# Float32 matmuls for the paired chunks, diagonal scaling of x, an earlier convolution and layer norm, and six raw slots with three split slots

## The chip, the cores and the metric

The kernel runs on the 8 cores of one Trainium2 chip. Each core computes 128 of the 1024 tokens and reads all weights. The metric is the device time in microseconds of the slowest core.

## The reference

One layer of a block with three parallel branches, batch 1, 1024 tokens, width 1024, memory of 256 rows, all in float32:

```
u = rmsnorm(x) ; proj = u @ w_in   -> b_a c_a x_a z_a | val gate z_b | q z_x | g_a g_b g_x
y_a = (silu(z_a) * b_a * dwconv3(c_a * x_a)) @ w_out_a
y_b = (silu(z_b) * silu(layernorm(dwconv31(val * sigmoid(gate)) + bias))) @ w_out_b
y_x = (silu(z_x) * softmax(q k^T / 16) v) @ w_out_x ;  k, v = rmsnorm(mem) @ w_kv   (4 heads)
x   = x + (sig(g_a) y_a + sig(g_b) y_b + sig(g_x) y_x) @ w_o ;  out = rmsnorm(x)
```

The convolutions are causal and depthwise, so each core also needs the 30 tokens ahead of its own (the halo).

## The kernel before

Weights come as a stream of 72 chunks of 1 MB (128 partitions x 2048 float32), in `CHUNK_ORDER`: `gate` and `val` in turns (chunks 0 to 7), `g_a`, `k`, `v` (8 to 19), `c_a` and `x_a` in turns (20 to 27), `z_a`, `b_a`, `z_b`, `q`, `z_x` (28 to 47), `out_a` and `g_x` in turns, `g_b` mixed with `out_x`, `out_b`, and `o`. One queue, SP, issues all transfers in order. A chunk lands in one of `RAW_SLOTS` = 4 raw slots (two more open late, `LATE_SLOTS`).

Matmuls are done in split form: ScalarE rounds a chunk to `w_hi` (line 532, in `round_to`), VectorE makes `w_lo` = raw - `w_hi` (line 770, in `split_to`), and PE adds hi x hi, lo x hi and hi x lo in the rounded format fp32r. There are `SPLIT_SLOTS` = 4 pairs of slots; rounding chunk m waits until PE is done with the one four split chunks before. A raw slot is free when its `w_lo` is done. `out_a` and `out_x` (`WHOLE`) are not split: PE multiplies the raw float32 chunk (line 1081).

`gate`, `val`, `c_a`, `x_a` are computed with the weights stationary, so that tokens lie along the free axis. `pair_chunk` issues for each of 8 input blocks and 2 output blocks one matmul of `w_hi` with hi and lo parts of u side by side (line 1107, 316 or 260 columns) and one of `w_lo` with the hi part (line 1109, 158 or 130). VectorE and ScalarE then add the two halves and multiply.

Before that, x and the halo are normalized: Square and Sqrt on ScalarE, the halo's squares and a reciprocal on VectorE, `xn_own` = x * rstd * norm_gain (line 800), the same for the halo (line 805); norm_gain is a 512 KB broadcast. PE transposes them (lines 1162, 1163) after `WARM_UP` = 22 matmuls of ones (line 1154); ScalarE and VectorE split the result into hi and lo. The memory rows go the same way (Square line 576, scaling line 829, `turn_mem` line 1179, split).

The 31-tap convolution of branch B is spread over the chunks by `PER_CHUNK`: behind each round ScalarE multiplies so many blocks by a tap (line 518), behind each split VectorE adds eight products at once (line 743) and computes blocks of its own taps (line 759). 23 taps are ScalarE's, 8 VectorE's; the work starts at chunk 11 and ends with `g_b`. The layer norm (lines 965 to 978 on VectorE, 692 to 701 on ScalarE, two matmuls with ones on PE) comes in the stretch of `g_b` and `out_x`, ahead of `out_b`. In every queue the order of the program is the order of the work: `tile_ready` first rounds (or splits) some chunks ahead and then waits for PE.

Of the kernel before, what the change touches and what calls it, by code (L numbers as in the profile page):

```python
# [15 lines left out]
P = 128  # L16
D = 1024
S = 1024
MEM = 256
# [25 lines left out]
RAW_SLOTS = 4  # L45
SPLIT_SLOTS = 4
# [16 lines left out]

def tiles(*kinds):
    return [(kind, n, h) for kind in kinds for n, h in HALVES]
# [5 lines left out]
CHUNK_ORDER = (in_turns("gate", "val") + tiles("g_a", "k", "v") + in_turns("c_a", "x_a")  # L71
# [8 lines left out]
WHOLE = ("out_a", "out_x")  # L80
# [51 lines left out]
WARM_UP = 22  # L132
# [13 lines left out]
def build(nc, x_own, x_halo, mem, weights, params, norm_g, mem_norm_g, final_g, out):  # L146
# [3 lines left out]
    with ctx:  # L150
# [32 lines left out]
        u_parts = sbuf("u_parts", [P, KB, 2 * WIN], F32R)  # L183
        u_hi = u_parts[:, :, 0:WIN]
        u_lo = u_parts[:, :, WIN:2 * WIN]
        glu = sbuf("glu", [P, KB, WIN])
        conv_b = sbuf("conv_b", [P, KB, TOK])
        merged = sbuf("merged", [P, D])
        tap_products = sbuf("tap_products", [P, 2, KB, TOK], at=place[0])
        raw_after_taps = sbuf("raw_after_taps", [P, CHUNK])  # L190
# [3 lines left out]
        xn_own = sbuf("xn_own", [P, D], at=at)  # L194
        xn_halo = sbuf("xn_halo", [P, D], at=at + block_bytes)
# [7 lines left out]
        c_sum = sbuf("c_sum", [P, PAIR, WIN_A], at=after_cx + 2 * block_bytes)  # L203
        c_low = sbuf("c_low", [P, PAIR, WIN_A], at=after_cx + 2 * block_bytes + aligned(PAIR * WIN_A * 4))
        x_sum = sbuf("x_sum", [P, PAIR, WIN_A], at=after_cx + 2 * block_bytes + 2 * aligned(PAIR * WIN_A * 4))
# [5 lines left out]
        at = region(6 * block_bytes)  # L211
        mem_rows = sbuf("mem_rows", [P, MB, D], at=at)
        norm_gain = sbuf("norm_gain", [P, D], at=at + 2 * block_bytes)
        mem_gain = sbuf("mem_gain", [P, D], at=at + 3 * block_bytes)
        halo_rows = sbuf("halo_rows", [P, D], at=at + 4 * block_bytes)
        gate_low = sbuf("gate_low", [P, PAIR, WIN], at=at + 5 * block_bytes)
        gate = sbuf("gate", [P, PAIR, WIN], at=at + 5 * block_bytes + aligned(PAIR * WIN * 4))
        val = sbuf("val", [P, PAIR, WIN], at=at + 5 * block_bytes + 2 * aligned(PAIR * WIN * 4))
# [5 lines left out]
        silu_z_b = sbuf("silu_z_b", [P, D], at=at + 5 * block_bytes)  # L224
# [10 lines left out]
        ln_work = sbuf("ln_work", [P, KB, TOK], at=at)  # L235
# [7 lines left out]
        ln_std = sbuf("ln_std", [P, TOK], at=at + 7 * block_bytes)  # L243
        ln_rstd = sbuf("ln_rstd", [P, TOK], at=at + 7 * block_bytes + TOK * 4)
        ln_sum = sbuf("ln_sum", [P, TOK], at=at + 7 * block_bytes + 2 * TOK * 4)
        ln_square_sum = sbuf("ln_square_sum", [P, TOK], at=at + 7 * block_bytes + 3 * TOK * 4)
# [41 lines left out]
        def pair_banks(kind, j):  # L288

            turn_of = 2 * j + {"gate": 0, "val": 1, "c_a": 1, "x_a": 2}[kind]  # L290
            return slice(turn_of % 3 * 2, turn_of % 3 * 2 + 2)
# [37 lines left out]
        first_half_hi = sem("first_half_hi")  # L329
        first_half_lo = sem("first_half_lo")  # L330
# [10 lines left out]
        mem_gain_loaded = sem("mem_gain_loaded")  # L341
# [8 lines left out]
        x_scaled = sem("x_scaled")  # L350
        x_turned = sem("x_turned")
        u_hi_done = sem("u_hi_done")
# [14 lines left out]
        gate_low_done = sem("gate_low_done")  # L367
        gate_summed = sem("gate_summed")
        gate_done = sem("gate_done")
        val_low_done = sem("val_low_done")  # L370
        val_summed = sem("val_summed")
# [21 lines left out]
        c_low_done = sem("c_low_done")  # L393
        c_summed = sem("c_summed")
        x_low_done = sem("x_low_done")
        x_summed = sem("x_summed")
# [50 lines left out]
        def _(sp):  # L447
            def load(c):
                slot, before, _ = RAW_PLACES[c]
                if before in SPLIT_AT:  # L450

                    sp.wait_ge(lo_done, SPLIT_AT[before] + 1)
                elif before is not None:

                    sp.wait_ge(chunk_done, before + 1)
                elif slot == RAW_SLOTS:

                    sp.wait_ge(b_turned, 2)
                elif slot > RAW_SLOTS:

                    sp.wait_ge(tap_added, ACT_TAPS - 1)
# [4 lines left out]
            sp.dma_start(norm_gain[:], norm_g.to_broadcast([P, D])).then_inc(gain_loaded, 16)  # L466
# [31 lines left out]
        def _(act):  # L498
# [37 lines left out]
            def tile_ready(kind, n, ahead=3):  # L536
# [3 lines left out]
            def pair_ready(kind, j, ahead=3):  # L540
# [23 lines left out]
            for f in range(2):  # L564
                u_round(f)
# [818 lines left out]
```

## Time and profile before

| | us |
|---|---|
| median of 3 runs (lowest, highest) | 300.41 (299.71, 302.3) |
| span of the profiled execution, core 3 | 302.8 |
| spans of the 8 cores in it | 292.9 to 302.8 |
| PE busy | 282.7 |
| VectorE busy | 244.8 |
| ScalarE busy | 226.5 |
| bytes moved | 79.70 MB, mean 263 GB/s |

The profile is of one execution, and its rows are of the slowest core in it, whose span is 2.4 us above the median of the runs. PE's busy time counts a matmul from its start to a modelled end, so consecutive matmuls overlap in the records; the distance between two starts is what a matmul costs.

### The profile page before, as it was taken

The numbers are of one execution on the slowest core, as the hardware profiler recorded it, in microseconds if no ns is written. First come the engines' busy times: TensorE is split into PE (matmuls) and PEld (weight loads), VectorE is DVE, ScalarE is ACT, GpSimd is POOL, SyncE is SP. The second block draws the span as 40 slices with busy tenths as digits, with TensorE's granted clock in tenths as the row PEclk, the third lists the DMA queues.
The fourth block names the chain that finished last, engine by engine and source line by source line (L and its number), as shares of the span: only waits on it lengthen the run. The fifth ranks groups of instructions, "written<-read, shape, count | busy, mean of one in ns | idle before, by whom it ended". The sixth has DMA issues, their size and how long they took to land.

```text
span 302.8 us, 4062 instructions; the slowest of 8 cores (292.9 to 302.8 us)
## 1 busy us (share of the span) xinstructions
PE 282.7 (93%) x1544; PEld 236.8 (78%) x1544; DVE 244.8 (81%) x259; ACT 226.5 (75%) x358; POOL 0.7 (0%) x6
## 2 busy tenths in 40 slices
PE   8699994999999999999999999999999999949992
PEld 8499993989999889999887678676756876427892
DVE  1675657886999996798999899799989992596974
ACT  3466738379999975788998899898789641895553
POOL 0000000000000000000000000000000000000000
PEclk9969999699999999999999999999999999987998
DMA  5999995898656568578889999999959999999101
GB/s 161 300 313 347 261 327 201 281 245 303 199 225 209 209 221 272 202 277 244 290 253 294 334 337 331 353 332 352 333 223 304 308 301 333 355 271 296 61 0 69
DMA packets 11872, 79.70 MB, mean 263 GB/s; under 512 B 1327, under 2 KB 1455, under 8 KB 2765
## 3 DMA queue, kind: packets, MB, share of 16 engines
q1 hardware_dynamic: 11853, 79.45, 79.5%
q8 instruction: 12, 0.20, 0.3%
q14 instruction: 7, 0.06, 0.1%
HBM read 78.92 MB, written 0.52 MB: 262 GB/s over the span
## 4 chain that ended last, share of the span: by engine, by line
PE 50%; DVE 20%; DMA 16%; ACT 7%; issue 6%; SPq 0%; DVEq 0%; ACTq 0%
PE main L1107 15%; DMA raw<-weights 13%; DVE w_lo L770 11%; PE main L1063 6%; PE main L1065 6%; PE main L1064 6%; PE main L1109 6%; ACT w_hi L532 4%; PE main L1125 3%; PE main L1124 3%; PE main L1123 3%; DMA norm_gain<-norm_g 2%; DVE conv_b L743 2%; ACT tap_products L518 1%; DVE conv_b L759 1%
## 5 line engine op out<-in xcount | busy, mean ns | idle before, releaser
L770 DVE TENSOR_TENSOR w_lo<-raw,w_hi 128x2048 fp32r<-128x2048 f32 x58 | 132.4, 2285 | 19.6 <-ACT w_hi L532 19.6
L532 ACT ACTIVATE w_hi<-raw 128x2048 fp32r<-128x2048 f32 x58 | 110.6, 1911 | 29.1 <-DMA raw<-weights 22.9
L1107 PE MATMUL main<-u_parts,w_hi 128*128 128x316 f32 (+1 forms) x256 | 68.3, 359 | 1.6 <-DVE w_lo L770 1.6
L1109 PE MATMUL main<-u_parts,w_lo 128*128 128x158 f32 (+1 forms) x256 | 60.7, 237 | 0.0
L518 ACT ACTIVATE tap_products<-glu,param 128x128 f32<-128x128 f32 x176 | 55.5, 390 | 1.7 <-DVE conv_b L743 1.7
L1063 PE MATMUL main<-w_hi,u_parts 128*128 128x512 f32 x128 | 52.8, 412 | 2.2 <-DVE w_lo L770 2.2
L1107 PEld LDWEIGHTS main<-u_parts,w_hi 128*128 128x128 f32 x256 | 51.4, 201 | 2.1 <-issue 1.8
L1109 PEld LDWEIGHTS main<-u_parts,w_lo 128*128 128x128 f32 x256 | 52.1, 204 | 0.0
L1065 PE MATMUL main<-w_hi,u_parts 128*128 128x512 f32 x128 | 50.6, 395 | 0.0
L1064 PE MATMUL main<-w_lo,u_parts 128*128 128x512 f32 x128 | 50.4, 393 | 0.0
L1063 PEld LDWEIGHTS main<-w_hi,u_parts 128*128 128x128 f32 x128 | 24.1, 188 | 10.3 <-DVE w_lo L770 2.8
L1065 PEld LDWEIGHTS main<-w_hi,u_parts 128*128 128x128 f32 x128 | 24.0, 188 | 5.8
L1064 PEld LDWEIGHTS main<-w_lo,u_parts 128*128 128x128 f32 x128 | 24.1, 188 | 5.6 <-issue 0.7
L743 DVE TENSOR_TENSOR conv_b<-conv_b,tap_products 128x1024 f32<-128x1024 f32 x22 | 26.8, 1218 | 0.0
L759 DVE SCALAR_TENSOR_TENSOR conv_b<-glu,param,conv_b 128x128 f32<-128x128 f32 x64 | 18.1, 346 | 1.1
L1125 PE MATMUL main<-mem_hi,w_lo 128*128 128x256 f32 x64 | 18.0, 281 | 0.0
L1124 PE MATMUL main<-mem_lo,w_hi 128*128 128x256 f32 x64 | 18.0, 281 | 0.0
L1123 PE MATMUL main<-mem_hi,w_hi 128*128 128x256 f32 x64 | 18.0, 281 | 0.0
L1065 PE MATMUL main<-w_hi,mem_lo 128*128 128x512 f32 x32 | 12.8, 399 | 0.0
L1064 PE MATMUL main<-w_lo,mem_hi 128*128 128x512 f32 x32 | 12.6, 394 | 0.0
L1063 PE MATMUL main<-w_hi,mem_hi 128*128 128x512 f32 x32 | 12.6, 392 | 0.0
L1123 PEld LDWEIGHTS main<-mem_hi,w_hi 128*128 128x128 f32 x64 | 12.1, 189 | 0.0
(184 smaller groups left out, 368.3 us busy)
## 6 DMA issues: line engine op xcount, KB each, us to landing
raw<-weights SPq DMA_DIRECT2D x64, 1024.0 KB, 7.8
raw_after_a<-weights SPq DMA_DIRECT2D x5, 1024.0 KB, 9.9
raw_after_taps<-weights SPq DMA_DIRECT2D x2, 1024.0 KB, 9.2
raw<-weights SPq DMA_DIRECT2D x2, 512.0 KB, 9.6
mem_rows<-mem SPq DMA_DIRECT2D x2, 512.0 KB, 12.6
x_res<-x_own SPq DMA_DIRECT2D x1, 512.0 KB, 5.0
norm_gain<-norm_g SPq DMA_DIRECT2D x1, 512.0 KB, 7.4
mem_gain<-mem_norm_g SPq DMA_DIRECT2D x1, 512.0 KB, 15.9
```

What stands on the lines that cost most here:

```text
L518: act.activation(tap_products[:, tap % 2, c, :], window, ACT.Copy, scale=weight).then_inc(tap_multiplied, 1)
L532: act.activation(w_hi[:, m % SPLIT_SLOTS, :], raw_chunk(n), ACT.Copy).then_inc(hi_done, 1)
L743: dve.tensor_tensor(conv_b[:], conv_b[:], tap_products[:, tap % 2, :, :], ALU.add).then_inc(tap_added, 1)
L770: dve.tensor_tensor(w_lo[:, m % SPLIT_SLOTS, :], raw_chunk(n), w_hi[:, m % SPLIT_SLOTS, :].bitcast(F32), ALU.subtract).then_inc(lo_done, 1)
L1063: pe.matmul(into, rows_hi[:, at, rows], hi, start=at == 0, stop=False)
L1064: pe.matmul(into, rows_hi[:, at, rows], lo, start=False, stop=False)
L1065: last = pe.matmul(into, rows_lo[:, at, rows], hi, start=False, stop=at == KB - 1)
L1107: pe.matmul(into.rearrange("p (a t) -> p a t", a=2), w_hi[:, slot, cols], both, start=at == 0, stop=False)
L1109: last = pe.matmul(into[:, 0:width], w_lo[:, slot, cols], u_hi[:, at, columns], start=False, stop=at == KB - 1)
L1123: pe.matmul(into, hi, mem_hi[:, at, :], start=at == 0 and b % 2 == 0, stop=False)
L1124: pe.matmul(into, hi, mem_lo[:, at, :], start=False, stop=False)
L1125: last = pe.matmul(into, lo, mem_hi[:, at, :], start=False, stop=at == KB - 1 and b % 2 == 1)
```

## The change

It does these things together.

- `gate`, `val`, `c_a`, `x_a` become `WHOLE`: one float32 matmul of the raw chunk with a float32 u (158 or 130 columns) for each pair of blocks, no split of these 16 chunks, no low copies and sums. A raw slot of such a chunk is free when PE is done with it. u is kept in float32 and, for the other chunks, in hi and lo parts of the own tokens.
- x is not scaled and transposed: PE multiplies the raw x rows with a diagonal matrix of rstd (`diag`, `halo_diag`); the gains are applied when ScalarE (f = 0, 2) and VectorE (f = 1, 3) copy the result out. The gain comes as 16 columns. The memory rows likewise, their gain at the split.
- Memory norm, memory transposes and copies move forward to the gate/val loop.
- The order becomes `k` 0, `g_a` 0, `k` 1, `g_a` 1, `v`, and the evictions on ScalarE follow it.
- The convolution has 20 taps on ScalarE and 11 on VectorE, starts at chunk 10 and ends with chunk 33; `c_a` and `x_a` chunks take (9, 7) instead of (2, 0). The layer norm moves to the stretch of `z_b` and `q`, the product with silu(z_b) behind the scores, the split of y_b behind `out_a`.
- 6 raw slots and 3 split slots for 4 and 4; `round_to` goes 2 chunks ahead instead of 3; the second late slot opens at `z_x` and waits for the squares of the layer norm; 19 warm-up matmuls for 22.

```diff
-RAW_SLOTS = 4
-SPLIT_SLOTS = 4
+RAW_SLOTS = 6
+SPLIT_SLOTS = 3
-CHUNK_ORDER = (in_turns("gate", "val") + tiles("g_a", "k", "v") + in_turns("c_a", "x_a")
+CHUNK_ORDER = (in_turns("gate", "val") + one_tile("k", 0) + one_tile("g_a", 0) + one_tile("k", 1) + one_tile("g_a", 1)
+               + tiles("v") + in_turns("c_a", "x_a")
-WHOLE = ("out_a", "out_x")
+WHOLE = PAIRED + ("out_a", "out_x")
-LATE_SLOTS = (CHUNK_AT["z_x", 0, 1], CHUNK_AT["out_x", 0, 1])
+LATE_SLOTS = (CHUNK_AT["z_x", 0, 1], CHUNK_AT["z_x", 1, 1])
-ACT_TAPS = 23
-CONV_FROM = CHUNK_AT["g_a", 1, 1]
-PER_CHUNK = {"g_a": (4, 0), "k": (8, 4), "v": (8, 4), "c_a": (2, 0), "x_a": (2, 0), ("out_a", 0): (5, 6),
-             ("out_a", 1): (5, 4), "g_x": (5, 4), ("g_b", 0): (8, 4)}
-PER_CHUNK_LATER = (3, 0)
+ACT_TAPS = 20
+CONV_FROM = CHUNK_AT["g_a", 0, 0]
+PER_CHUNK = {"g_a": (4, 1), "k": (8, 4), "v": (8, 5), "c_a": (9, 7), "x_a": (9, 7)}
+PER_CHUNK_LATER = (4, 2)
-WARM_UP = 22
+WARM_UP = 19
...
+            load(RAW_SLOTS)
             sp.dma_start(param[:], params).then_inc(param_loaded, 16)
-            for c in range(RAW_SLOTS + 3, CHUNKS):
+            for c in range(RAW_SLOTS + 1, CHUNKS):
...
             for j in range(PAIRS):
                 pair_ready("gate", j)
                 if j >= 1:
-                    act.wait_ge(gate_summed, j)
-                act.activation(gate_low[:], main[:, pair_banks("gate", j), WIN:2 * WIN],
-                               ACT.Copy).then_inc(gate_low_done, 1)
...
+                    act.wait_ge(glu_done, j)
+                act.activation(gate[:], pair_bank("gate", j, WIN), ACT.Sigmoid).then_inc(gate_done, 1)
+                if j == 0:
+                    mem_norm()
...
+            for n in range(2):
+                tile_ready("k", n)
+                act.activation(in_two(k_hi, n), two_banks("k", n), ACT.Copy).then_inc(k_hi_done, 1)
                 tile_ready("g_a", n)
                 act.activation(merged[:, half(n)], one_bank("g_a", n), ACT.Sigmoid).then_inc(g_a_done, 1)
...
+            act.wait_ge(ln_scaled, 1)
+            for c in range(KB):
+                act.activation(conv_b[:, c, :], conv_b[:, c, :], ACT.Silu, scale=param[:, PC_LN_G + c:PC_LN_G + c + 1],
+                               bias=param[:, PC_LN_B + c:PC_LN_B + c + 1]).then_inc(ln_swished, 1)
...
+            dve.tensor_scalar(diag[:], ident[:], rstd[:, 0:1], None, ALU.mult).then_inc(diag_done, 1)
...
+            dve.tensor_reduce(ln_sum[:], conv_b[:].rearrange("p c t -> p t c"), AX.X, ALU.add).then_inc(ln_summed, 1)
+            split_to(end_of("z_b", 0) + 2)
             y_a_product(0)
...
+            split_to(end_of("q", 0) + 3)
+            dve.wait_ge(ln_root, 1)
+            dve.reciprocal(ln_rstd[:], ln_std[:]).then_inc(ln_rstd_done, 1)
...
-                        pe.matmul(into.rearrange("p (a t) -> p a t", a=2), w_hi[:, slot, cols], both,
-                                  start=at == 0, stop=False)
-                        last = pe.matmul(into[:, 0:width], w_lo[:, slot, cols], u_hi[:, at, columns],
-                                         start=False, stop=at == KB - 1)
+                        last = pe.matmul(into[:, b, :], raw_chunk(c)[:, cols], u[:, at, columns],
+                                         start=at == 0 and b == 0, stop=at == KB - 1 and b == PAIR - 1)
...
                 pair_chunk("val", j, all_tokens, WIN)
+                if j == 1:
+                    turn_mem(0)
+                    turn_mem(1)
+                if j == 2:
+                    turn_mem(2)
+                    turn_mem(3)
+
+
+            pe.wait_ge(gate_done, PAIRS)
+            pe.wait_ge(mem_lo_done, KB)
+            key_tile(0)
+            pe.wait_ge(u_lo_done, 1)
             tile("g_a", 0)
+            pe.wait_ge(glu_done, PAIRS)
+            key_tile(1)
             tile("g_a", 1)
```

## Rows read from the trace of the kernel before

**Rows 1.** The page, busy time, share of the span and instructions of an engine.
```profile
PE 282.7 (93%) x1544; PEld 236.8 (78%) x1544; DVE 244.8 (81%) x259; ACT 226.5 (75%) x358; POOL 0.7 (0%) x6
```

**Rows 2.** Busy time by stretch: length, busy of each engine, PE clock, DMA share, GB/s.
```profile
16.00:60.10 44.10, 39.84 (x270) 39.19 (x270) 29.12 (x27) 27.39 (x30) 0.00 (x0) 0.87 0.88 287
60.10:116.96 56.86, 56.86 (x343) 50.30 (x342) 53.04 (x61) 49.72 (x95) 0.00 (x0) 1.00 0.69 232
116.96:146.83 29.87, 29.87 (x258) 29.87 (x256) 24.14 (x29) 24.84 (x39) 0.00 (x0) 1.00 0.74 247
146.83:208.20 61.37, 59.18 (x259) 46.49 (x259) 56.93 (x48) 56.97 (x90) 0.00 (x0) 1.00 0.97 324
208.20:267.04 58.84, 58.84 (x237) 38.66 (x235) 48.10 (x60) 41.48 (x72) 0.00 (x0) 1.00 0.91 307
267.04:303.00 35.96, 26.13 (x128) 21.96 (x128) 26.49 (x28) 19.69 (x26) 0.00 (x0) 0.87 0.43 132
```

**Rows 3.** The chain that ended last, from 240 to 272: start, us, what.
```profile
246.29 12.28 DMA raw<-weights
258.60 1.92 ACT w_hi L532
260.54 2.20 DVE w_lo L770
262.75 0.95 DVE ln_rstd L975
...
271.21 0.79 PE main L1063
```

**Rows 4.** Timeline of the front: start, us, what, idle before it.
```profile
1.09 8.05 PE L1154 MATMUL main<-ones 128*128 128x128 f32 x44 [1.09 <-DVE ones L790]
...
7.61 0.15 DVE L797 RECIPROCAL stat<-stat 128x1 f32<-128x1 f32 x1
...
9.25 1.28 DVE L800 SCALAR_TENSOR_TENSOR xn_own<-x_res,stat,norm_gain 128x1024 f32<-128x1024 f32 x1 [1.49 <-DMA norm_gain<-norm_g]
...
12.05 0.21 PE L1162 MATMUL main<-ident,xn_halo 30*128 30x30 f32 x1 [2.91 <-DVE xn_halo L805]
...
12.45 0.24 PE L1162 MATMUL main<-ident,xn_halo 30*128 30x30 f32 x1
```

**Rows 5.** Timeline of PE, 45 to 53: val's last matmuls, memory turns.
```profile
46.03 0.35 PE L1107 MATMUL main<-u_parts,w_hi 128*128 128x316 f32 x1
...
46.29 0.34 PE L1107 MATMUL main<-u_parts,w_hi 128*128 128x316 f32 x1
...
50.11 0.66 PE L1179 MATMUL turn<-ident,mem_rows 128*128 128x128 f32 x4 [2.63 <-DVE mem_rows L829]
52.41 0.60 PE L1107 MATMUL main<-u_parts,w_hi 128*128 128x316 f32 x1 [1.64 <-DVE w_lo L770]
```

**Rows 6.** Timeline of PE at 125: a c_a/x_a chunk.
```profile
125.09 0.34 PE L1107 MATMUL main<-u_parts,w_hi 128*128 128x260 f32 x1
...
125.33 0.34 PE L1107 MATMUL main<-u_parts,w_hi 128*128 128x260 f32 x1
```

**Rows 7.** Groups of instructions in 7.9 to 9.2: busy us, mean ns.
```profile
L1154 PE MATMUL main<-ones 128*128 128x128 f32 x12 | 1.5, 275 | 0.0
```

**Rows 8.** Timeline of ScalarE at 76: a round and eight products.
```profile
76.02 1.90 ACT L532 ACTIVATE w_hi<-raw 128x2048 fp32r<-128x2048 f32 x1
77.83 2.43 ACT L518 ACTIVATE tap_products<-glu,param 128x128 f32<-128x128 f32 x8
```

**Rows 9.** Timeline of VectorE at 78: split, add, four taps.
```profile
78.33 2.29 DVE L770 TENSOR_TENSOR w_lo<-raw,w_hi 128x2048 fp32r<-128x2048 f32 x1
80.53 1.22 DVE L743 TENSOR_TENSOR conv_b<-conv_b,tap_products 128x1024 f32<-128x1024 f32 x1
81.86 1.14 DVE L759 SCALAR_TENSOR_TENSOR conv_b<-glu,param,conv_b 128x128 f32<-128x128 f32 x4
```

**Rows 10.** The tile mem_rows: count, ns min/median/max, first and last start.
```profile
L576 ACT ACTIVATE mem_squares<-mem_rows x2: 1042/1052/1062, 29.5 to 30.6; 128x1024 f32<-128x1024 f32 x2
```

**Rows 11.** Timeline of ScalarE at 35: a table load and the sigmoid behind it.
```profile
35.51 1.28 ACT L606 ACT_TABLE_LOAD   x1
36.80 0.47 ACT L606 ACTIVATE gate<-gate 128x316 f32<-128x316 f32 x1
```

**Rows 12.** Timeline of ScalarE at 265: the layer norm's silus.
```profile
265.79 3.19 ACT L701 ACTIVATE conv_b<-conv_b,param 128x128 f32<-128x128 f32 x8
```

More of the change, by code:

```diff
@@ L181, in build @@
         x_res = sbuf("x_res", [P, D])
[L183 to L185 removed]
+        gains = sbuf("gains", [P, 2 * KB])
+        diag = sbuf("diag", [P, P])
+        halo_diag = sbuf("halo_diag", [P, HALO + 2])
+        u = sbuf("u", [P, KB, WIN])
+        u_hi = sbuf("u_hi", [P, KB, TOK], F32R)
+        u_lo = sbuf("u_lo", [P, KB, TOK], F32R)
         glu = sbuf("glu", [P, KB, WIN])
@@ L208, in build @@
         y_b_lo = sbuf("y_b_lo", [P, KB, TOK], F32R, at=at + block_bytes)
-        at = region(6 * block_bytes)
+        at = region(5 * block_bytes)
         mem_rows = sbuf("mem_rows", [P, MB, D], at=at)
[L213 to L218, printed above, removed]
+        halo_rows = sbuf("halo_rows", [P, D], at=at + 2 * block_bytes)
+        gate = sbuf("gate", [P, PAIR, WIN], at=at + 3 * block_bytes)
         q_rows = sbuf("q_rows", [P, D], at=at)
@@ L286, in two_banks, with pair_bank @@
             return main[:, bank[kind, n]:bank[kind, n] + 2, 0:width]
-        def pair_banks(kind, j):
-            turn_of = 2 * j + {"gate": 0, "val": 1, "c_a": 1, "x_a": 2}[kind]
-            return slice(turn_of % 3 * 2, turn_of % 3 * 2 + 2)
+        def pair_bank(kind, j, width):
+            first = {"gate": 0, "val": 2, "c_a": 2, "x_a": 4}[kind]
+            return main[:, first + j % 2, 0:PAIR * width].rearrange("p (b t) -> p b t", b=PAIR)
         def half(n):
@@ L618, in _ @@
                 act.activation(in_two(k_hi, n), two_banks("k", n), ACT.Copy).then_inc(k_hi_done, 1)
+                tile_ready("g_a", n)
+                act.activation(merged[:, half(n)], one_bank("g_a", n), ACT.Sigmoid).then_inc(g_a_done, 1)
             for n in range(2):
@@ L853, in _ @@
-                dve.tensor_tensor(val[:], main[:, pair_banks("val", j), 0:WIN], val[:], ALU.add).then_inc(val_summed, 1)
-                if j == 0:
-                    split_to(RAW_SLOTS + 1)
-                dve.wait_ge(val_summed, j + 1)
-                dve.wait_ge(gate_done, j + 1)
-                dve.tensor_tensor(glu[:, PAIR * j:PAIR * j + PAIR, :], val[:], gate[:], ALU.mult).then_inc(glu_done, 1)
-            mem_rest(1)
-            split_to(end_of("g_a", 0) + 1)
-            mem_rest(2)
@@ L862, in _ @@
-            split_to(end_of("g_a", 0) + 2)
-            mem_rest(3)
+                    mem_rest(1)
+                if j == 2:
+                    mem_rest(2)
+                    mem_rest(3)
             dve.wait_ge(glu_done, PAIRS)
@@ L1240, in _ @@
                 turn_rows(gated_z_a, n).then_inc(b_turned, 1)
+                if n == 0:
+                    pe.wait_ge(v_lo_done, 2)
+                    pe.wait_ge(ln_summed, 1)
+                    pe.matmul(main[:, 0, 0:TOK], ones[:], ln_sum[:], start=True, stop=True).then_inc(mean_done, 1)
             for n in range(2):
                 tile("q", n)
+                if n == 0:
+                    pe.wait_ge(ln_squares_summed, 1)
+                    pe.matmul(main[:, 1, 0:TOK], ones[:], ln_square_sum[:], start=True, stop=True).then_inc(var_done, 1)
             for n in range(2):
@@ L1296, in _ @@
                 turn_rows(y_x, n).then_inc(y_x_turned, 1)
-            pe.wait_ge(ln_summed, 1)
-            pe.matmul(main[:, 0, 0:TOK], ones[:], ln_sum[:], start=True, stop=True).then_inc(mean_done, 1)
             pe.wait_ge(gated_a, 2)
@@ L1304, in _ @@
             part("g_b", 1, 1)
-            pe.wait_ge(ln_squares_summed, 1)
-            pe.matmul(main[:, 1, 0:TOK], ones[:], ln_square_sum[:], start=True, stop=True).then_inc(var_done, 1)
-            pe.wait_ge(z_b_done, 2)
-            for n in range(2):
-                turn_rows(silu_z_b, n).then_inc(z_b_turned, 1)
             whole_part("out_x", 0, 1, y_x_t)
```

342 lines of the change are left out of this document (144 added, 198 removed).

## The prediction

> **What bounds the kernel now.** I read the page's busy times first [rows 1]: PE is busy 93% of the span, VectorE 81%. PE sets the time, and only its gaps, its slow-clock stretches and its own instructions are worth anything. The table of stretches [rows 2] says where the gaps are. From 60.1 to 146.8 PE never stops. From 146.8 to 208.2 it loses 2.2 us, up to 267.0 nothing. The losses lie in the front (39.8 busy of 44.1 us, mean clock 0.87) and behind 267 (mean clock 0.87). The chain of waits shows the late one [rows 3]: a chunk whose transfer takes 12.3 us stands in VectorE's queue ahead of the layer norm of branch B; the first `out_b` matmul starts at 271.21, 4.2 us after PE ran dry (at 267.04, the stretch's edge), and its first record takes 0.79 us, a slow-clock duration. In the front PE idles 2.9 us until the normalized rows exist [rows 4], and ahead of 50.11 another 2.6 us for the scaled memory rows [rows 5].
>
> **Matmuls, as float32.** A record's cost is the distance between starts, not its duration. For gate and val the pair w_hi (316 columns) and w_lo (158) repeats every 0.26 us, for c_a and x_a (260 and 130) every 0.24 us [rows 5, 6]: 128 x 0.259 + 128 x 0.234 = 63.1 us (thousandths are means over the group). A float32 product is two records. Twelve records of 128 columns at full clock cover 1.5 us with the last one's 0.275 in it, so 0.11 us each [rows 7]: two passes over 128 columns at 2.4 GHz (0.107) and about 5 ns. 158 columns give 0.137 a record, 0.274 a product; 130 columns 0.227. That is 128 x (0.274 + 0.227) = 64.1 us: 1.0 us more, 1.9 added in gate/val and 0.9 taken off in c/x. PE gains nothing by the first edit. Bounds: no less than 61 (passes alone); no more than 141 us, if a record cost the whole 0.275 us that its row gives as duration, which the 0.11 us spacing of the same records excludes.
>
> **What it takes off the other engines.** 16 splits leave: ScalarE 16 x 1.81, VectorE 16 x 2.20 (starts to starts, [rows 8, 9]), 29 and 35 us. With 24 products (0.305 each), the low copies and the sums, ScalarE loses about 40 us and VectorE, which takes 24 more taps (0.285) and 3 fewer adds (1.22), about 42. All of that is cover, not path, unless one of them is late somewhere. So the working below is a ledger of each queue in order.
>
> **Front.** The 2.7 us of the norm_gain broadcast are gone from the first transfers (VectorE had its reciprocal at 7.76 and waited until 9.25 for it; the broadcast landed some 2.7 us behind the halo rows, an estimate from its 7.4 us against the halo's 5.3 and the issues between). diag needs that reciprocal and one small VectorE operation: 8.0. The 38 warm-up records end near 8.4 (44 end at 9.14, the last ones 0.11 apart). Turning costs 8 halo+own pairs at 0.40 to 0.43 at full clock before [rows 4]; now each own product is two records, but the row size changes half as often: I take 4.2 us (bounds 3.4 and 5.2). First gate matmul: 12.6 instead of 15.98. Without the 2.9 us idle I also expect no slow clock at 14 to 20.
>
> Four pair chunks follow, 16 x 0.274 = 4.38 us each: PE stands at 30.1 before `turn_mem(0)`. The memory rows are the trouble. Before, they had landed by 29.5 and 30.6, when their Squares start [rows 10], behind four chunks after the first; now five chunks are ahead (3.1 us more) and the broadcast (2.7) is not: 31.0, at best 28.5. Then ScalarE's second Square with its accumulator read 1.2, a table load 1.28 (a sigmoid now comes before this Sqrt), root and reciprocal 0.5, and two VectorE scalings, 1.9 (bounds 1.3 and 2.5): 35.5. PE waits 5.4 us. Before, its wait there brought the slow clock: the mean of 0.87 over 44.1 us [rows 2] is 5.7 us of work in two spells, and the records behind the wait are long [rows 5]. I take half, 2.7. With 1.7 of memory transposes and four more chunks, 17.5, the keys start at 35.5 + 1.7 + 17.5 + 2.7 = 57.4, where `g_a` started at 60.1. Gain 2.7 us, and all four memory turns are done.
>
> The row shows a sigmoid starting 0.01 us after its table load's 1.28 [rows 11]. The Trainium skill (ScalarE: Activation LUTs, What ACT_TABLE_LOAD costs) adds a drain of about 1.38 us to each switch; by that this wait would be 1.4 us longer and the sum 1.4 higher; the trace disagrees.
>
> **g_a, k and v.** PE's own work is 56.9 less 0.4 of turns = 56.5 us. But the evictions are moved: ScalarE takes `g_a` half 1 only after `round_to(17)`, that is two rounds and sixteen products. It starts them when key half 1 is copied, 1.0 us after that half ends on PE; PE then has 5.6 us of `g_a`. ScalarE needs 1.0 + 2 x (1.81 + 2.34) + 0.6 = 9.9 us. `value_tile(0)` waits for g_a_done 2: PE stalls 4.3 us. Bounds: 3.5 to 5. A stall of that length brought a slow clock both other times; I add 2.5. V ends at 57.4 + 56.5 + 6.8 = 120.7 (before: 117.0).
>
> **c_a and x_a.** PE needs 8 x 3.63 = 29.0 us. VectorE is the slower one now: nine products and seven taps a chunk mean an add (1.22 and 0.1 between), and 7 x 0.285 = 2.0, so 3.3 us a chunk against PE's 3.6, and to this come v_lo, the cx products and conv A. It also cannot prepare: the add of chunk 22 needs products that ScalarE makes only after v_hi(1), 2.9 us behind the end of v. From there to the first split of `z_a` I count 6 chunk steps (3.3, one with two adds 4.6) = 21.1, v_lo 1.2, three cx 1.3, two conv A pairs 2.3, the split 2.2: 28.1. PE starts `z_a` 31.0 after v instead of 29.0, at 151.7 (before 146.83).
>
> **z_a to z_x.** PE's own work was 61.4 - 2.2 = 59.2 us, plus 0.4 for the two layer norm sums. Per chunk PE needs 2.8. VectorE needs 2.2 for the split, plus up to `z_b` three adds, cx, two conv A pairs, two gatings and ln_sum (1.9), 32 us over ten chunks where PE needs 28.5: stalls of 3.7. Behind it the layer norm stands in the same queues: Square sum ahead of the split of chunk 42 (1.2), reciprocal and scaling ahead of 45 (0.9), and on ScalarE a table load and eight silus (3.2 [rows 12]) ahead of rounding 46: from the end of `q` 0.6 + 1.3 + 3.2 + 1.8 + 2.3 = 9.2 us until w_lo 46 exists, where PE has work for about 7: 2.1. Together 7.9. With three split slots a round waits for the chunk three back; 5.6 us of PE work then cover 4.1 of splitting, so that alone costs nothing. Ends at 151.7 + 59.6 + 7.9 = 219.2, before 208.2.
>
> **From there on.** The convolution and layer norm are out of the way, and float32 `out_a`/`out_x` need no splits: 58.8 - 0.4 = 58.4 to 277.6. The last stretch was 35.8 us to the end of the span (302.8). It loses the 4.2 us gap and the slow clock it brought (0.87 over 36 us is 4.7; I put 2.6 on work, the rest on idle), and gains 0.7, as three slots make the merge late once: 29.9. End at 307.5. Transfers: PE now takes more than 3.1 us a chunk nearly everywhere, so six raw slots never run dry; the 12 us landings go, without a gain beyond the 4.2.
>
> **Sum.** Against 302.8: front -2.7, g_a/k/v +6.4, c/x +1.1 (31.0 for 29.9), z stretch +6.1, tail -0.4 and -5.9 = +4.6, with roundings +4.7. The profiled execution's span stands 2.4 us above the median of the runs shown, 300.4. Forecast 305.0.
>
> **Rivals.** (1) The other side: VectorE and ScalarE keep ahead between v and `z_x`, as their totals (VectorE's 244.8 falls to about 203) would allow. That removes 2.0 + 7.9 us: 295.1, faster by 1.8%. It decides where VectorE's 28.1 us behind v is under 26. For it: totals; against: the queue orders. Had the `g_a` eviction no stall either, 288.3. (2) The memory rows are ready when PE wants them (landing by 25.5): -5.4 - 2.7, 296.9. Against: they stand behind 6 MB. (3) More slow clock: the stalls of 2 to 4 us in the z stretch lower it twice more, +5: 310. For it: the clock of [rows 2] was low around each long gap. (4) Float32 records cost more than their columns: between 64 and 141 us for the 256 products; at 80 us, 321. Against: [rows 7].
>
> **Chances.** Forecast 0.46, within 301 to 308; (1) 0.26; (2) 0.08; (3) 0.14; (4) 0.03; the rest spreads about no change. Range 291 to 310. One per cent (3 us) is about what can be told from no change. Faster 0.33 (most of 1 and 2), same 0.24 (the lower end of the forecast), slower 0.43.
>
> **What would show it.** First gate record at 12 to 13 and a PE gap near 30 released by mem_rows: front right. A PE gap of 4 us before the first v matmul, released by ScalarE's `merged`: the eviction. `z_a` waiting for w_lo with no DMA behind it, and several such gaps up to `z_x`, DMA share under 0.9 there: the VectorE term. No gap before `out_b`: the tail. Wrong it is if PE runs from 60 to 200 without gaps (rival 1), or if 158-column float32 records start more than 0.15 us apart (rival 4).

## The result and the profile after

| | us |
|---|---|
| median after (lowest, highest of 5) | 319.9 (319.31, 326.47) |
| median before, beside it (lowest, highest of 5) | 301.14 (299.71, 324.19) |
| ratio, 95% interval | 1.0633 (1.0576 to 1.0691) |
| forecast | 305.0, range 291 to 310 |

The change makes the kernel 6% slower, and the time lies outside the range. The ratio compares only executions whose two dies took about equally long: for the changed kernel two of five, both with cores of each die at a lower clock, and for before all but the 324.19. The table of cores is the first thing to read: span and mean granted clock of each core in the profiled execution of the changed kernel.

```profile
core 0: 304.5 us, clock 0.972
core 1: 305.1 us, clock 0.973
core 2: 302.0 us, clock 0.978
core 3: 304.2 us, clock 0.973
core 4: 317.4 us, clock 0.892
core 5: 317.5 us, clock 0.887
core 6: 304.4 us, clock 0.973
core 7: 306.3 us, clock 0.974
```

Six cores end at 302 to 306 us, where the ledger (the sum of the prediction, stretch by stretch) put the span at 307.5. Two take 317, and the metric is the slowest core. PE busy by stretch says where core 4 loses it (length, busy of PE and its instructions, granted clock, DMA share, GB/s):

```profile
38.00:43.30 5.30, 5.30 (x41) 1.00 0.50 148
43.30:99.00 55.70, 53.01 (x333) 0.81 0.78 240
103.00:204.00 101.00, 100.51 (x514) 0.81 0.72 234
204.00:314.00 110.00, 103.32 (x454) 1.00 0.80 257
```

From 43.3 to 204 us PE was granted 0.81 of full speed, a level that no row of before showed. It covers 160 us and ends by itself in the middle of dense work. Below it is called "the level", and the clock of 1.00 beside it the usual clock. What it does to a matmul stands in the same view of core 1 and then core 4, in stretches without a gap (18 us of v, 22 us of c_a and x_a):

```profile
100.00:118.00 18.00, 18.00 (x79) 1.00 0.36 126
122.00:144.00 22.00, 22.00 (x200) 1.00 0.81 270
```

```profile
105.00:123.00 18.00, 18.00 (x70) 0.81 0.40 131
130.00:152.00 22.00, 22.00 (x167) 0.81 0.74 237
```

The count takes in a record that only reaches into the stretch, so one duration (0.39 and 0.43 us for 512 columns, 0.28 and 0.31 for 130) is added before dividing. A 512-column record costs 18.39/79 = 0.233 us and then 18.43/70 = 0.263, a 130-column float32 record 22.28/200 = 0.111 and then 22.31/167 = 0.134: 13 and 20% more. If every record of the 153.5 us that PE was busy at 0.81 is charged with the smaller of the two, that is 153.5 x (1 - 0.233/0.263) = 17.5 us. Some of it falls into waits that shrink, as VectorE and ScalarE don't slow down (a `w_lo` of line 743 takes 2.29 us on both cores, a `w_hi` of line 523 1.91). PE's waits on core 1 and on core 4 (what, released by whom, us in total, times, longest):

```profile
PE main L1011 <- DVE w_lo L743: 7.6, 7, 2.1
PE main L1011 <- ACT merged L595: 4.3, 1, 4.3
PE turn L1136 <- DVE mem_rows L795: 4.2, 1, 4.2
```

```profile
PE turn L1136 <- DVE mem_rows L795: 4.7, 1, 4.7
PE main L1011 <- DVE w_lo L743: 4.2, 4, 1.8
PE main L1011 <- ACT merged L595: 3.6, 1, 3.6
```

17.5 - (7.6 - 4.2) - (4.3 - 3.6) = 13.4, and core 4's span is 12.3 above core 1's. The estimate is rough. It leaves out the stretches at half clock, of which core 1 has one that core 4 lacks (core 1's mean clock is 0.86 from 204.1 to 216.4, core 4's 1.00 from 204 on).

Core 1 is the one to hold against the ledger. Its busy time by stretch (length, busy PE, PEld, DVE, ACT, POOL, clock, DMA share, GB/s), to be read beside [rows 2]:

```profile
12.60:31.10 18.50, 18.50 (x126) 18.27 (x124) 1.86 (x3) 4.19 (x6) 0.00 (x0) 0.91 0.99 336
31.10:43.30 12.20, 8.01 (x50) 8.01 (x50) 3.73 (x8) 6.18 (x11) 0.00 (x0) 0.86 0.73 259
43.30:89.90 46.60, 46.60 (x338) 44.09 (x336) 31.22 (x32) 33.72 (x58) 0.00 (x0) 1.00 0.81 260
89.90:94.30 4.40, 0.11 (x2) 0.04 (x1) 4.30 (x8) 4.40 (x11) 0.00 (x0) 1.00 0.92 296
94.30:148.70 54.40, 52.75 (x352) 47.78 (x352) 47.34 (x101) 40.21 (x111) 0.00 (x0) 0.97 0.59 199
148.70:204.10 55.40, 51.21 (x218) 39.74 (x219) 52.93 (x38) 46.66 (x55) 0.00 (x0) 1.00 0.97 319
204.10:216.40 12.30, 10.22 (x40) 7.93 (x40) 7.29 (x4) 7.14 (x8) 0.00 (x0) 0.86 1.00 340
216.40:274.60 58.20, 58.20 (x237) 38.66 (x236) 30.46 (x27) 29.20 (x32) 0.00 (x0) 1.00 0.89 294
274.60:303.00 28.40, 24.37 (x130) 19.90 (x128) 22.47 (x23) 14.83 (x17) 0.00 (x0) 0.99 0.33 94
```

And the turns of its PE timeline that the forecast named (start, us, what, idle before it and its releaser):

```profile
11.97 1.24 PE L1051 MATMUL main<-u,raw 128*128 128x158 f32 x5
...
35.30 0.66 PE L1136 MATMUL turn<-ident,mem_rows 128*128 128x128 f32 x4 [4.19 <-DVE mem_rows L795]
...
94.26 0.71 PE L1011 MATMUL main<-w_hi,mem_hi 128*128 128x512 f32 x1 [4.29 <-ACT merged L595]
...
118.30 1.95 PE L1051 MATMUL main<-u,raw 128*128 128x130 f32 x16
...
148.73 0.48 PE L1011 MATMUL main<-w_hi,u_hi 128*128 128x512 f32 x1 [1.69 <-DVE w_lo L743]
...
274.61 0.80 PE L1011 MATMUL main<-w_hi,y_b_hi 128*128 128x512 f32 x1
```

The 2.91 us wait of [rows 4] is gone, the 2.6 us of [rows 5] have become 4.19 on the same tile, and the late chain of [rows 3] is gone: `out_b` follows `out_x` without a gap.

### The profile page after: what moved, and what is told of

It reads as the page before. It is cut to its first block, busy times and chain, and to the rows that moved or that the text cites. A ratio compares the mean times of both kernels' runs of the same rounds, so it can differ in the third digit from the quotient of the medians.

```text
span 317.5 us, 4014 instructions; the slowest of 8 cores (302.0 to 317.5 us)
## 1 busy us (share of the span) xinstructions
PE 297.9 (94%) x1554; PEld 253.5 (80%) x1554; DVE 205.3 (65%) x252; ACT 191.4 (60%) x312; POOL 0.7 (0%) x6
## 4 chain that ended last, share of the span: by engine, by line
PE 74%; ACT 9%; DMA 7%; DVE 4%; issue 3%; SPq 2%; ACTq 0%
PE main L1051 17%; PE main L1011 12%; PE main L1012 11%; PE main L1013 11%; PE main L1029 9%; DMA mem_rows<-mem 7%; ACT w_hi L523 4%; PE main L1067 3%; PE main L1066 3%; PE main L1065 3%; ACT tap_products L509 2%; DVE w_lo L743 2%; PE turn L1074 1%; SPq L456 1%; PE turn L1136 1%
## 5 line engine op out<-in xcount | busy, mean ns | idle before, releaser
L743 DVE TENSOR_TENSOR w_lo<-raw,w_hi 128x2048 fp32r<-128x2048 f32 x42 | 95.7, 2288 | 24.4 <-ACT w_hi L523 24.3
L523 ACT ACTIVATE w_hi<-raw 128x2048 fp32r<-128x2048 f32 x42 | 79.7, 1910 | 28.0 <-PE main L1013 22.1
L1051 PE MATMUL main<-u,raw 128*128 128x158 f32 (+1 forms) x512 | 73.9, 315 | 0.0
L1051 PEld LDWEIGHTS main<-u,raw 128*128 128x128 f32 x512 | 73.4, 217 | 0.1
L1011 PE MATMUL main<-w_hi,u_hi 128*128 128x512 f32 x128 | 55.4, 433 | 4.2 <-DVE w_lo L743 4.2
L1012 PE MATMUL main<-w_lo,u_hi 128*128 128x512 f32 x128 | 53.2, 416 | 0.0
L1013 PE MATMUL main<-w_hi,u_lo 128*128 128x512 f32 x128 | 53.1, 415 | 0.0
L1011 PEld LDWEIGHTS main<-w_hi,u_hi 128*128 128x128 f32 x128 | 26.2, 204 | 12.0 <-issue 4.8
L1013 PEld LDWEIGHTS main<-w_hi,u_lo 128*128 128x128 f32 x128 | 26.1, 204 | 5.7
L1012 PEld LDWEIGHTS main<-w_lo,u_hi 128*128 128x128 f32 x128 | 26.2, 205 | 5.6 <-issue 0.7
```

Source lines behind the costliest of these rows:

```text
L523: act.activation(w_hi[:, m % SPLIT_SLOTS, :], raw_chunk(n), ACT.Copy).then_inc(hi_done, 1)
L743: dve.tensor_tensor(w_lo[:, m % SPLIT_SLOTS, :], raw_chunk(n), w_hi[:, m % SPLIT_SLOTS, :].bitcast(F32), ALU.subtract).then_inc(lo_done, 1)
L1011: pe.matmul(into, rows_hi[:, at, rows], hi, start=at == 0, stop=False)
L1012: pe.matmul(into, rows_hi[:, at, rows], lo, start=False, stop=False)
L1013: last = pe.matmul(into, rows_lo[:, at, rows], hi, start=False, stop=at == KB - 1)
L1051: last = pe.matmul(into[:, b, :], raw_chunk(c)[:, cols], u[:, at, columns], start=at == 0 and b == 0, stop=at == KB - 1 and b == PAIR - 1)
```

## The experiments

An execution "shows the level" in what follows when the mean clock of the two cores of a pair (0 and 1, 2 and 3, 4 and 5, 6 and 7) is under 0.945. The level itself, 0.81 in a stretch, is read from profiled executions only; in the others it is inferred from this mean, and before was never profiled with it. One affected pair is enough to lengthen the execution, mostly by 11 us or more. So medians jump, and the count of executions and of pairs says more than they do. The last column is the cores of the profiled execution that were not in it.

| kernel | executions with the level | pairs | median us (range) | spans without it |
|---|---|---|---|---|
| before, beside all of these | 6 of 51 | 9 of 204 | 300.7 to 304.1, once 317.8 | 293 to 303 |
| after, twice | 11 of 11 | 25 of 44 | 319.9, 326.7 | 302 to 306 |
| e1 before, float32 products | 0 of 12 | 0 of 48 | 303.74 (300.92 to 305.48) | 295 to 304 |
| e2 after, bf16 products | 6 of 6 | 16 of 24 | 321.52 (320.94 to 322.55) | 306 to 308 |
| e3 g_a early | 5 of 5 | 14 of 20 | 316.84 (316.6 to 317.65) | 298 to 300 |
| e4 memory rows early | 6 of 6 | 17 of 24 | 328.2 (327.25 to 333.35) | 297 to 299 |
| e5 before, one gap more | 1 of 4 | 2 of 16 | 305.76 (304.79 to 325.53) | 298 to 305 |
| e6 four gaps filled | 4 of 4 | 8 of 16 | 322.96 (322.74 to 323.11) | 300 to 301 |
| e7 two gaps filled | 6 of 6 | 13 of 24 | 321.52 (318.86 to 322.89) | 300 to 305 |
| e8b u rounded | 4 of 4 | 11 of 16 | 331.06 (321.81 to 332.34) | 302 to 305 |
| e9b before, float32 of raw data | 2 of 4 | 2 of 16 | 321.19 (316.56 to 324.23) | 308 to 317 |
| e10 zero weights | 0 of 4 | 0 of 16 | 308.19 (307.74 to 308.42) | 303 to 306 |
| e11 slots 4 and 4 | 2 of 4 | 5 of 16 | 311.19 (303.08 to 320.2) | 297 to 301 |
| e12 e11 and g_a early | 4 of 5 | 10 of 20 | 315.65 (298.25 to 327.0) | 291 to 297 |
| e13 filled with data | 5 of 5 | 17 of 20 | 323.59 (323.16 to 335.38) | none |
| e14 e12, filled with data | 4 of 4 | 15 of 16 | 322.43 (314.72 to 327.65) | none |
| e15 e12, no warm-up | 6 of 6 | 19 of 24 | 322.15 (321.79 to 323.19) | none |
| e16 zero paired weights | 6 of 6 | 14 of 24 | 322.12 (320.36 to 323.0) | 304 to 305 |
| e17 zero other weights | 5 of 6 | 9 of 24 | 319.19 (308.01 to 321.07) | 304 to 306 |

The runs e1 to e18 were made on four chips. Before showed the level in 1 of 24 executions on one, 0 of 7, 1 of 13, and 4 of 7 on the fourth, where e13 to e15 ran. The last one matters: before can show the level too. The five executions of before beside the first result aren't in the 51, as their clocks aren't on record; one of them took 324.19 us. e8 and e9, first forms of e8b and e9b, needed more SBUF than there is and gave no time.

**Float32 products alone (e1), and taken out again (e2).** e1 keeps before's schedule; the low part is dropped and the sum adds the product twice. e2 takes the upper 16 bits of both operands, four times over.

```diff
-  pe.matmul(into, w_hi[:, slot, cols], both, ...)            # and w_lo x u_hi
+  pe.matmul(into, w_hi[:, slot, cols].bitcast(F32), u_hi[:, at, columns].bitcast(F32), ...)   # e1
-  pe.matmul(into[:, b, :], raw_chunk(c)[:, cols], u[:, at, columns], ...)
+  for again in range(4): pe.matmul(into[:, b, :], w16, u16, ...)                              # e2
```

> The kernel before, with only the paired matmuls changed: for each pair of blocks one float32 matmul (158 or 130 columns) of w_hi and the hi part of u takes the place of the two rounded ones. The 16 chunks are still split, all else stays; the lo parts of these products are left out, and the other half of each sum reads the same columns. Theory A (dense float32 products of the pair chunks bring the third clock level, 0.81, that the changed kernel shows from 43 us to 204 us): granted mean clock of some cores about 0.89, their spans near 315, the run 312 to 320. Theory B (the new schedule, with less idle early, brings it): clock about 0.97 on all cores and 300 to 303, as the products themselves cost 1 us more.

> The changed kernel, with each float32 matmul of the pair chunks replaced by four bfloat16 matmuls of the same columns on the upper halves of the same words (values are only approximate): the passes over the array and the schedule stay. Theory A: no level 0.81, mean clock near 0.97, run 303 to 308. Theory B: 0.81 as in the changed kernel, run 317 to 320. If the four loads cost more than the float32 record's, gate and val stretch by up to 4 us on each theory.

e1's time is before's within 1% (ratio 0.9965, 0.9929 to 1.0): in that schedule float32 records cost no more than the split ones that they replace. e2 keeps the level, but in the four affected cores of its profile it begins near 215 us:

```profile
101.50:215.60 114.10, 107.93 (x845) 1.00 0.80 265
215.60:316.00 100.40, 98.15 (x375) 0.81 0.67 216
```

So float32 products of rounded operands in the old schedule didn't bring it in 12 executions, and the new schedule brings it without float32 products. e1 has a weakness: its operands are rounded, so the lower bits of every factor are zero. e8b and e9b were made for that.

**Two waits taken away (e3, e4).**

```diff
-  tile_ready("g_a", n)
+  tile_ready("g_a", n, 1 if n else 2)      # e3: one round less ahead of g_a's second sigmoid
-  for b in range(MB): sp.dma_start(mem_rows[:, b, :], ...)   # behind chunk 5
+  ...                                      # e4: the same transfers behind chunk 2
```

> The changed kernel, with ScalarE's eviction of g_a half 1 ahead of the round and eight products of chunk 17 (one chunk ahead instead of two). The ledger of the prediction: the PE gap ahead of the first v matmul falls from 4.3 to about 0.5 us, and with the slow clock it brought 4 to 6 us go at that point; VectorE, the next bound up to z_x, gives some 2 to 3 of them back: 2 to 4 us faster than the changed kernel. Rival (the gap is covered by VectorE's lag anyway): within 1 us of the changed kernel.

> The changed kernel, with the memory rows issued behind chunk 2 instead of behind chunk 5. Ledger: they land about 9 us sooner, PE's gap of 4 to 5 us near 31 goes, with the half clock behind it: 5 to 7 us faster than the changed kernel by the time the keys start, unless chunks 3 to 5, now 3 us later, become what PE waits for (then under 3). Rival: the third clock level takes it back, as more dense work meets it: within 2 us.

On cores without the level both gain. In e3 the 4.3 us wait for `merged` shrinks to 0.7 and the spans fall from 302 to 306 down to 298 to 300, some 5 us where 2 to 4 were expected: VectorE gave nothing back (7.7 us of waits for `w_lo`, before the edit 7.6). In e4 the wait for the memory rows is gone and the spans are 297 to 299, the 5 to 7 us expected. The executions of e4 are nevertheless no faster than after's. Its core 1 is in the level twice, with the 160 us again, and PE at full clock between:

```profile
16.00:176.40 160.40, 156.34 (x907) 0.81 0.76 236
176.40:221.80 45.40, 41.24 (x181) 1.00 1.01 333
221.80:323.00 101.20, 97.85 (x374) 0.81 0.65 213
```

Starts so far: 16, 43, 148, 215 and 222 us. All but the first come 3 to 9 us behind an idle stretch of PE that all cores have at nearly the same place of the program; ahead of the first, e4's core 1 had been at work since 5.73 us without a gap, 4 us of that on gate products. That gave a theory: a common pause and the common return bring the level.

**A pause put in (e5), pauses filled (e6, e7).**

```diff
+  pe.wait_ge(conv_a_taps, (TAPS_A - 1) * PAIR * (PAIRS - 1))    # e5, before z_a in the kernel before
+  def busy(at, count):                                          # e6, e7
+      for _ in range(count): pe.matmul(main[:, at, 0:P], ones[:], ones[:], start=True, stop=True)
```

> The kernel before with one wait more: TensorE waits ahead of z_a's products of the first convolution tile until VectorE has done the taps of the last pair, which in the trace of before ends about 2.7 us after TensorE wants to go on (147.0 to 149.7). Theory H1, that the slow clock level (0.8125 of full) comes when all cores resume dense matmuls together after one short idle stretch: the level appears from about 152 to 155 us on in a good share of the executions, and the run takes 312 to 320 us. Theory H2, that it comes from the busier schedule of the changed kernel as a whole: no 0.8125, mean clock 0.96 to 0.98 on all cores, and the run takes 302 to 306 us, the gap's 2.7 us and no more.

> The changed kernel with TensorE's idle stretches filled by float32 products of ones that nobody reads: 20 ahead of the memory rows' turn, 20 ahead of v's product, 10 ahead of z_a's and 10 ahead of z_x's. Nothing of the output changes. H1 (the common idle stretch and the return from it bring the level 0.8125): no or few 0.8125 stretches, mean clock 0.96 to 1.0, 300 to 306 us; the half-clock stretches behind the gaps shrink too. H2 (the dense schedule brings it): more work, not less, so the level stays, 317 to 322 us.

> The same with the fillings ahead of z_a and z_x alone; the gaps at the memory rows (31 to 35 us) and ahead of v (90 to 94 us) stay. H1: the level that starts at 43 us, about 5 us after the clock is back from the first gap, stays, and the run takes 317 to 320 us. H2: 317 to 320 us as well, so this run tells only which gap the level hangs on: were it z_a's or z_x's, 304 to 307 us.

The pause cost before its 2.8 us and little more (ratio 1.0126, 1.0061 to 1.0191), and the level came in one of four executions, against 7 without it beside them: too few to tell. e6 is the clearer one. Its PE hardly waits and stays at clock 1.00 into the level, on core 0:

```profile
12.00:39.90 27.90, 27.21 (x211) 26.99 (x211) 6.11 (x12) 9.94 (x15) 0.00 (x0) 1.00 0.98 329
39.90:199.70 159.80, 159.31 (x901) 146.09 (x901) 119.30 (x167) 108.58 (x214) 0.00 (x0) 0.81 0.70 230
```

An idle PE shortly before is not what the level needs. What e6 did gain is on cores 2, 3, 6 and 7: 300 to 301 us for 302 to 306.

**What is multiplied (e8b, e9b, e10, e16, e17).** e8b rounds u alone, from the first val chunk on, and leaves the weights whole. e9b's sums add the product twice, as e1's do.

```diff
-  raw_chunk(c)[:, cols], u[:, at, columns]
+  raw_chunk(c)[:, cols], u_full_hi[:, at, columns].bitcast(F32)     # e8b
-  return np.ascontiguousarray(np.stack(chunks))
+  return np.zeros((len(chunks), P, CHUNK), np.float32)              # e10; e16, e17: only kinds in, or not in, PAIRED
```

> The changed kernel with one edit: from the first val chunk on, the float32 products take u rounded (the hi part, whose lower bits are zero) instead of the full float32 u. Same records, columns and waits; gate, val, c_a and x_a lose the part of u below the rounding. Theory D (the 0.8125 level answers to what the float32 products of full data draw): the level is gone or much rarer than in the changed kernel, 304 to 309 us without it. Theory H2 (the packed schedule alone brings it, with weights that aren't zero): 317 to 321 us, mean clock 0.88 to 0.9 on at least one pair of cores in every execution.

> The kernel before with float32 products of full data for gate, val, c_a and x_a (from the second chunk on): raw weights and an unrounded u, in place of the rounded operands that e1 gave them. Splits and sums are still done, a raw slot of these chunks also waits for PE, and VectorE copies u once more in the front. Theory D: the level 0.8125 appears, where e1 had none in 12 executions: 314 to 322 us. H2: no more of it than before, mean clock 0.96 to 0.98, 302 to 308 us with the extra copy and the later slots.

> The changed kernel with all weights zero, every instruction and wait as it is (the output is then x's norm alone). If the 0.8125 level answers to the current of the multipliers (theories D and H2 both need this in some measure), it is gone: mean clock 0.97 to 0.98 on all cores, 304 to 307 us. If it answers to the activity of the instructions whatever they multiply: 317 to 321 us as the changed kernel.

> The changed kernel with the weights of gate, val, c_a and x_a (the float32 chunks) zero, all others as they are; instructions and waits are unchanged. With zero weights throughout (e10) the level 0.8125 was gone. If the float32 products of the front bring it: gone or rare here, 307 to 310 us. If the whole load does: it begins later than 43 us, in the z stretch or behind 200, and the run takes 316 to 322 us.

> The reverse: only gate, val, c_a and x_a keep their weights, all other weights are zero. If the float32 products bring the level by themselves: it begins at 16 to 50 us or in the c_a/x_a stretch (121 to 148), 316 to 322 us. If both kinds of load are needed: none, 307 to 310 us.

e10 has every instruction and wait of the changed kernel, and no pair of cores in the level in four executions, with seven executions of before beside it. The changed kernel itself wasn't run on that chip, but its near copies e8b, e11 and e12 were, and had the level in 10 of 13. e10 is the change without the level: 308.19 us, ratio to before with real weights 1.0203 (1.0129 to 1.0277). The level therefore answers to the numbers that are multiplied. e8b says that the level doesn't need the lower bits of u: 11 of 16 pairs. e9b is slower at the usual clock already (308 to 317): its core 1 waits 13.0 us for `w_lo`, before's core 1 4.6. Whether the later slots or the extra copy of u cause that wasn't separated. Two of its 16 pairs show the level, too few to call. e16 and e17 split the load. First e16's core 4 (float32 chunks zero), then e17's core 0 (all others zero):

```profile
39.00:92.00 53.00, 50.84 (x368) 1.00 0.77 251
101.00:154.00 53.00, 51.31 (x354) 1.00 0.60 201
154.00:314.00 160.00, 157.04 (x601) 0.81 0.77 252
```

```profile
16.80:98.00 81.20, 76.81 (x480) 0.81 0.77 261
106.00:176.60 70.60, 70.11 (x394) 0.81 0.58 200
176.60:313.00 136.40, 128.78 (x566) 1.00 0.83 271
```

With zeros in the float32 chunks the level waits for the z stretch (154 us in all three affected pairs of the profile), although g_a, k and v had their data. With data in the float32 chunks alone it comes at 16.8, 5 us behind the first gate product, and holds on while zeros are multiplied from 57.6 to 127 us. Either load suffices, and the front is only the first chance.

**Slots (e11), a candidate (e12), filling with data (e13, e14), a slower start (e15), and the changed kernel again (e18).**

```diff
-RAW_SLOTS = 6
-SPLIT_SLOTS = 3
+RAW_SLOTS = 4                      # e11; e12 with e3's edit too; e14 and e15 start from e12
+SPLIT_SLOTS = 4
-  pe.matmul(main[:, at, 0:P], ones[:], ones[:], ...)
+  pe.matmul(main[:, at, 0:P], x_res[:, 0:P], u[:, 4, 0:P], ...)     # e13, e14
-WARM_UP = 19
+WARM_UP = 0                        # e15
```

> The changed kernel with 4 raw slots and 4 split slots, as before. If six raw slots, by which PE never waits for a transfer, are what lets all cores run densely long enough for the level (a form of H2): the level is rare and the DMA waits come back, 303 to 309 us. If not: 317 to 322 us.

> A candidate for a version that beats both: the changed kernel with 4 raw and 4 split slots, and g_a's second eviction ahead of the roundings (as in e3). By the ledger it is e11 less the 4.3 us wait ahead of v: spans of 293 to 297, 298 to 300 us where no pair of cores is at 0.8125. With the level it is 312 to 316. Theory H2 expects it in at least as many executions as e11's two of four, D in as many.

> e6 with other operands in the filling products: columns of x times columns of u instead of ones times ones (zero weights took the 0.8125 level away, so equal numbers may be as good as idleness). Theory S (a step from little to much switching, on all cores at nearly the same time, brings the level): stretches of 0.8125 that begin near 40, 148 or 215 us are gone; those that begin at the first gate (16 us) stay; fewer pairs of cores than e6's 9 of 16, and 300 to 303 us in some executions. Theory L (the level comes by chance under a load that is high in all versions of the changed kernel, gap or no gap): as many as e6, 318 to 323 us.

> e12 (4 raw and 4 split slots, g_a's eviction early) with such products of data ahead of z_a and z_x, so that PE hardly idles from the first gate product to the end. Theory S: 0.8125 in fewer executions than e12's four of five, and 298 to 301 us where it is absent. Theory L: in as many or more, 311 to 327 us.

> e12 without the 19 warm-up products, so that the first gate products run at half clock for several us and the load rises in two steps, as it does in the kernel before. It costs 2 to 4 us: 300 to 303 us where no pair is at 0.8125. Theory S with the first products as the trigger: the level in at most two of five executions. Theory L: in four of five as e12, 313 to 320 us.

> The changed kernel itself, beside the two on the same chip, since the chips differ (before showed the level in 4 of 7 executions on one and in 1 of 17 on another): 317 to 326 us, the level on at least one pair of cores in every execution.

With 4 and 4 slots (e11) the memory rows stand behind two chunks less, and the 4.2 us wait goes: 297 to 301 us. The level is still there in two of four. e12 is the fastest profiled schedule at the usual clock, 291.3 to 296.5 us in this profile:

```profile
core 2: 291.3 us, clock 0.998
...
core 7: 296.5 us, clock 0.986
```

That execution took 298.25 us, where before took 301.49 to 304.53 beside it; the other four took 311 to 327. So no version of the changed kernel beats before in the median. e13 and e14 finish the theory of the pause: with data in the gaps, e13's core 2 goes into the level at 21.7 us, in the midst of gate and val, and 17 of 20 pairs are in it. (The expectation gives e6 9 pairs of 16; the count is 8.)

```profile
12.50:21.70 9.20, 9.20 (x59) 9.20 (x58) 1.48 (x2) 2.77 (x3) 0.00 (x0) 0.81 1.00 329
21.70:182.00 160.30, 159.81 (x963) 150.58 (x962) 102.06 (x163) 101.37 (x218) 0.00 (x0) 0.81 0.65 220
```

(The first line's 0.81 is a mean of half and full clock.) e15's softer start (27 records from 12 to 19 us on core 4, 38 from 19 to 24) doesn't keep it away either; there it begins at 26 to 27 us. These three ran on the chip where before showed it too, which weakens the comparison with e12. e18 gave the level in six of six, on the chip where before beside it had none in seven.

## Why the prediction was wrong

The direction was right at a chance of 0.43; the size was not, since all of the range ended below the result.

**The step that failed** is the clock term: "I take half, 2.7", "I add 2.5" and rival 3, "More slow clock [...] +5: 310". The sum priced only the half clock behind long gaps, the one thing that [rows 2] showed, and gave a lower clock in steady work no price at all. The runs put in its place a second level, 0.81, on at least one pair of cores in 11 of 11 executions of the changed kernel, worth 12.3 us in the profiled execution, and more where it comes twice on one pair. The Trainium skill (TensorE: Matmul & The Clock Gate, Seeing it yourself) tells of a limit on peak current: 13/16 of the clock when three cores of a die run dense matmuls, not with operands of zeros or ones. This case's trace agrees on the level (0.81) and on zeros (e10). It does not agree on the die: cores 4 and 5 had it and 6 and 7 did not. Nor does it agree that the level lasts as long as the load: it ends at 204 us with PE busy on both sides. And before, whose PE is busy 201 to 205 of the 207 us from 60 to 267 on all eight cores, had it in 6 of 51. By that rule before would have been at 0.81 in nearly every execution, and taking it as a rival with a chance was open to a forecast even so.

**The rest of the ledger held**, on core 1, in most rows:

| step | forecast | core 1 |
|---|---|---|
| first gate product | 12.6 | 11.97 |
| wait for the memory rows | 30.1 to 35.5 | 31.11 to 35.30 |
| keys start | 57.4 | 55.87 |
| 158 and 130 columns, a record | 0.137, 0.1135 | 0.134 (98 in 13.33 us), 0.111 |
| wait ahead of v, released by g_a's sigmoid | 4.3 | 4.29 |
| c_a starts | 120.7 | 118.30 |
| wait for w_lo ahead of z_a | 2.0 | 1.69 |
| z_a starts | 151.7 | 148.73 |
| waits for w_lo from there to z_x | 7.9 | 5.9 (7.6 less the 1.69) |
| out_b starts, gap ahead of it | 277.6, none | 274.61, none |
| span | 307.5 | 305.1 |

Part of the agreement is luck, as the half clock was misplaced too. Reckoned as (1 - clock) x length, core 1 lost some 1.7 us to it four times. The first was from 12.6 to 31.1 (clock 0.91), where none was expected. The next two came behind the memory rows (0.86) and ahead of 100 us (0.97 over 54.4 us), for the 2.7 and 2.5 put down. The last was ahead of `out_a` (0.86 from 204.1), where the sum had none and rival 3 had 5. There it makes up for waits for `w_lo` that were 2.0 us shorter than forecast. One addition of the prediction is off as well: 31.0 + 1.2 + 1.28 + 0.5 + 1.9 is 35.9, not 35.5.

The wait ahead of z_a came as forecast, for `w_lo`, behind VectorE's sums and taps of the c_a/x_a stretch. Rival 1 (VectorE ahead) is excluded by the waits for `w_lo`, rival 2 by the wait for the memory rows, rival 4 by the cost of the records. Without the level the change is 2% slower (e10), against 1.5% in the forecast (305.0 for 300.41). As a time, e10's 308.19 us is 3 above the forecast, though: every execution with its cores on record took 1.7 to 2.0 us more than its slowest span, while the forecast took 2.4 off the ledger's span. The ledger also started from before's slowest core, 302.8 us; before's eight spans have a mean of 296.5, the changed kernel's six without the level 304.4.

**What stays open.** What it is in the new schedule that raises the level's frequency from 6 executions in 51 (2 in 44 on three of the four chips) to every one of 11. Excluded or made unlikely as its one cause: float32 products (e2; e1 with rounded operands only, and e9b's 2 of 4 with whole ones leave it open that they help), idle stretches (e6, e13), six raw slots (e11: 2 of 4), the warm-up (e15, on the chip where before had the level too). Nor is it a PE that is busier from the keys on: before is busy 98% of the time there, the cores of the changed kernel without the level 151 to 152 of the 161 us from 43 to 204. Zero weights show that the load of real numbers is needed. A common pause remains possible as one of several helps (e5: 1 of 4), and was not separated from chance.

## What to carry to other kernels

Add up the ledger for the usual clock, but ask then whether the whole machine may run it: on eight cores, a new order of the same work can bring a pair of cores to 0.81 of the clock far more often, and one such stretch (12 us) costs more than most gaps are worth. e4 took some 6 us off every core at the usual clock, and at 328.2 us it was no faster than the changed kernel (319.9 and 326.7). Read the table of cores first, judge a schedule by its cores at the usual clock and its frequency of the level apart, and repeat the execution often enough to count it, on more than one chip and with real data: with zero weights the changed kernel took 308 us, with real ones 319 and more.

## What the runs showed of the hardware

- A granted clock of 0.81 of full that comes for a pair of cores (0/1, 2/3, 4/5, 6/7), begins on both at the same place within 0.3 us (43.3 and 43.5 in the changed kernel), lasts 160 us (43.3 to 204, 16 to 176.4, 39.9 to 199.7, 154 to 314) unless the work ends first, even when zeros are multiplied for some 70 us of it (e17), and can come again after (e4).
- At 0.81 a 512-column fp32r record costs 13% more (0.233 to 0.263 us), a 130-column float32 record 20% more (0.111 to 0.134); the clock alone would make it 1/0.81, 23%.
- All weights zero: none of 16 pairs had the level (e10). Zeros in part of the chunks don't keep it away (e16 14 of 24, e17 9 of 24).
- The chips differ: before showed the level in 4 of 7 executions on one and in 2 of 44 on the three others.
